# Units of 192 places for experts with an odd number of 64-row steps, and weights loaded group by group

## What was changed

It has five parts.

1. **Wide units.** The places of an expert are counted in steps of 64. An expert with an odd number of steps, three or more, gets one unit of 192 places; its other places, and all other experts, go to units of 128. Expert 0 always has a wide unit, and there are at least two wide ones and two others. The wide units come first. In one, the last 64 places have their rounded and their rest rows side by side in one stationary operand of 128 (`hu2`, `hid2`), so two products per contraction tile, with the rounded and with the rest weights, do what the three do for the first 128. The lower half of the result (rest rows) is copied up by ScalarE and added to the upper half by VectorE, then gated, multiplied and turned in a path of its own.
2. **Loads per group.** Each group but the half chunk's two has a load of its own into one of six buffers of 1 MiB, in the order in which the groups are used. Rows are 2 KB for gate and up, 1.5 KB or 1 KB for down. There are 19 loads a unit.
3. **The tables.** VectorE works out both kinds of units, where each place goes (25 columns of 128 rows instead of 16), and how many wide units there are.
4. **`y_rows`** has 26 units to be zeroed instead of 17; the result of a wide unit's last 64 places is stored on its own.
5. **Loops.** Every engine has the first (wide) unit in line, a loop over wide units and a loop over the others; ScalarE, VectorE and SyncE have the first unit after the wide ones in line too.

The core of the diff (tables, allocations and the last parts left out):

```diff
-RAWS, RING = 3, 4
-RAW_COLS, RING_COLS = 4 * SLAB, 4 * 4 * P
+RAWS, RING = 6, 4
+RAW_COLS, RING_COLS = 2 * SLAB, 4 * 4 * P
...
-                    def load(u, e, i, first=False):
...
+                    def load(u, e, g, first=False):
+                        chunk, k0, kn, ns = GROUPS_OF[g]
+                        if g in HALVES:
+                            sp.wait_ge(grp_split, u * NGRP + HALVES[1] + 1)
...
+                        slot, nth = raw_place(g)
                         if not first:
+                            freed = LOADED[LOADED.index(g) - RAWS]
+                            sp.wait_ge(grp_split, u * NGRP + (freed + 1 + (0 if nth == 0 else NGRP)))
+                        cols = slice(k0 * P, (k0 + kn) * P)
+                        if chunk < HALF_CHUNK:
+                            src = w_gu1[e, 4 * chunk:4 * chunk + ns, :, cols]
                         else:
+                            src = w_dn1[e, 4 * (chunk - D0):4 * (chunk - D0) + ns, :, cols]
+                        sp.dma_start(rawr[:, slot, 0:ns * kn * P].rearrange("p (n c) -> p n c", n=ns),
+                                     src.rearrange("n p c -> p n c")).then_inc(slot_in[slot], 16)
...
+                    def unit(u, after_wide):
+                        for g in range(NGRP):
+                            if g != HALVES[1]:
+                                load(u, e, g)
+                            if g == RAWS:
+                                if after_wide:
+                                    sp.wait_ge(y2_taken, u * 2 + 1)
+                                    sp.dma_start(y_rows[u, 0:OVER, :], yu2[0:OVER, :]).then_inc(y2_stored, 16)
+                                sp.wait_ge(y_taken, u * 2 + 2)
+                                sp.dma_start(y_rows[u + NE], yu[:, :]).then_inc(y_stored, 16)
...
+                    def lift_over(u, c):
+                        n = min(2, FT - 2 * c) * 2 * P
+                        act.wait_ge(made2, u * NCHUNK + (c + 1))
+                        nc.scalar.copy(sum2[0:OVER, 0:n], ps[OVER:CAP, over_bank(c), 0:n]).then_inc(over_up, 1)
+                    def gate_over(u, c):
+                        act.wait_ge(over_sum, u * NCHUNK + (c + 1))
+                        act.wait_ge(hid_turned, u * NCHUNK + (c + 2))
+                        nc.scalar.activation(sg2..., sum2..., ACT.Silu).then_inc(gated2, 1)
...
+                    def sum_over(u, c):
+                        dve.wait_ge(over_up, u * NCHUNK + (c + 1))
+                        v.tensor_tensor(sum2[0:OVER, 0:n], ps[0:OVER, over_bank(c), 0:n], sum2[0:OVER, 0:n], ALU.add
+                                        ).then_inc(over_sum, 1)
+                    def make_over(u, c):
+                        dve.wait_ge(gated2, u * NCHUNK + (c + 1))
+                        v.tensor_tensor(of, up, of, ALU.mult).then_inc(made2, 1)
...
+                def group_over(u, g):
+                    chunk, k0, kn, ns = GROUPS_OF[g]
...
+                    for kk in range(kn):
+                        k = k0 + kk
+                        for m, ring in enumerate((whr, wlr)):
+                            w = ring_group(ring, g)[:, kk].rearrange("p s c -> p (s c)")
+                            ins = mm(ps[:, over_bank(chunk), 0:ns * P], a[:, k, :], w, start=(k + m == 0),
+                                     stop=(k == last and m == 1))
...
+                def wide_unit(u, first=False):
+                    for g in range(NGRP):
+                        if g in (0, 2) and not first:
+                            pe.wait_ge(y2_taken, u * 2 + (g // 2))
+                        group(u, g)
+                        if first and g == 0:
+                            turn_over(16)
+                        group_over(u, g).then_inc(grp_used, 1)
+                        if g in TURN_AFTER:
+                            turn_hidden(u, TURN_AFTER[g], True)
+                        if g == TOKENS_AFTER:
+                            pe.wait_ge(hu_lo_ready, u + 1)
+                            pe.wait_ge(over_sum, u * NCHUNK + NCHUNK)
+                            turn_rows(u * 16 + 32)
+                        if g == OVER_AFTER:
+                            pe.wait_ge(hu_lo_ready, u + 2)
+                            turn_over(u * 16 + 32)
```

More of the change, by code:

```diff
@@ L44 @@
 CAP = P
-MAXU = (2 * T + NE * (CAP - 1)) // CAP
+OVER = CAP // 2
+MAXU = (2 * T + NE * (CAP - 1)) // CAP + 1
+NWIDE = 2
+NCOL = NE + MAXU
+NQ = 2 * T // OVER + 2
 SLAB = KT * P
@@ L110, with raw_place @@
 TURN_AFTER = {4: 0, 6: 1, 8: 2, 10: 3, 12: 4, 13: 5}
[L111 to L122, removed]
+TOKENS_AFTER, OVER_AFTER = 14, 17
+HALVES = (2 * HALF_CHUNK, 2 * HALF_CHUNK + 1)
+LOADED = [g for g in range(NGRP) if g not in HALVES]
+PER_SLOT = len(LOADED) // RAWS
+assert NGRP % RING == 0 and len(LOADED) % RAWS == 0
+def raw_place(g):
+    at = LOADED.index(g)
+    return at % RAWS, at // RAWS
 class Tally:
@@ L1015, in _ @@
                         take_y(1)
-                        body(u)
+                        body(u, wide)
+                    for g in range(RING):
+                        round_group(0, g)
+                    load_silu()
+                    rows_upper(1)
+                    body(0, True, True)
+                    act.wait_ge(table_ready, 1)
+                    n = act.value_load(units[0:1, 0:1], min_val=2 * NWIDE, max_val=MAXU)
+                    wide = act.value_load(units[0:1, MAXU + 2:MAXU + 3], min_val=NWIDE, max_val=NE)
+                    with act.Fori(1, wide) as u:
+                        unit(u, True, True)
+                    unit(wide, False, True)
+                    with act.Fori(wide + 1, n) as u:
+                        unit(u, False, False)
                     act.wait_ge(y_stored, n * 16 + 16)
                     act.wait_ge(grp_used, n * NGRP + 3)
-                    nc.scalar.copy(yu[:, 0:SEQ], ps[:, 2, :]).then_inc(y_end, 1)
+                    nc.scalar.copy(yu[:, 0:SEQ], ps[:, 2, :]).then_inc(y_taken, 1)
                     act.wait_ge(grp_used, n * NGRP + 4)
-                    nc.scalar.copy(yu[:, SEQ:D], ps[:, 3, :]).then_inc(y_end, 1)
+                    nc.scalar.copy(yu[:, SEQ:D], ps[:, 3, :]).then_inc(y_taken, 1)
                     def square(i):
@@ L1626, in _ @@
                     rows_rest(1)
-                    body(0)
+                    body(0, True, True)
                     coefficients(L, "post_ffn", 5, False)
                     dve.wait_ge(table_ready, 1)
-                    n = dve.value_load(units[0:1, 0:1], min_val=2, max_val=MAXU)
-                    with dve.Fori(1, n) as u:
-                        for g in range(RING):
-                            split_group(u, g)
-                        body(u)
+                    n = dve.value_load(units[0:1, 0:1], min_val=2 * NWIDE, max_val=MAXU)
+                    wide = dve.value_load(units[0:1, MAXU + 2:MAXU + 3], min_val=NWIDE, max_val=NE)
+                    with dve.Fori(1, wide) as u:
+                        unit(u, True, True)
+                    unit(wide, False, True)
+                    with dve.Fori(wide + 1, n) as u:
+                        unit(u, False, False)
                     for i, c in enumerate(LAST_ORDER):
@@ L1965, in turn_hidden @@
                                                   ident)
+                    if wide:
+                        pe.wait_ge(made2, u * NCHUNK + (c + 2))
+                        pe.sem_inc(issue_now, 1)
+                        for j in range(min(2, FT - 2 * c)):
+                            ins = nc.tensor.transpose(ps[:, 6 + c % 2, 2 * P + j * OVER:2 * P + (j + 1) * OVER],
+                                                      sg2[0:OVER, j * P:(j + 1) * P], ident[0:OVER, 0:OVER])
                     ins.then_inc(hid_turned, 1)
@@ L1970, in _, with unit @@
                 turn_rows(16)
-                def body(u):
+                def unit(u):
                     for g in range(NGRP):
-                        group(u, g)
+                        if g in (0, 2):
+                            pe.wait_ge(y2_taken, wide * 2 + (g // 2))
+                        group(u, g).then_inc(grp_used, 1)
                         if g in TURN_AFTER:
```

413 lines of the change are left out of this document (284 added, 129 removed).

## The program it belongs to

```python
def _moe_swiglu(h, router, wg, wu, wd):
    logits = jnp.einsum('bld,de->ble', h, router).astype(jnp.float32)
    probs = jax.nn.softmax(logits, axis=-1)
    top_p, top_i = lax.top_k(probs, TOP_K)                 # TOP_K = 2
    top_p = top_p / jnp.sum(top_p, axis=-1, keepdims=True)
    combine = jnp.sum(jax.nn.one_hot(top_i, N_EXPERTS) * top_p[..., None], axis=-2)
    out = jnp.zeros(h.shape, jnp.float32)
    for e in range(N_EXPERTS):                             # N_EXPERTS = 8
        ye = _swiglu(h, wg[e], wu[e], wd[e])               # 1024 -> 1408 -> 1024
        out = out + combine[..., e:e + 1] * ye
    return out
```

## Where the time went without the edit

| what | value |
|---|---|
| median of three runs | 2162.74 us |
| the profiled execution, its own time | 2165.82 us |
| its span in the trace | 2164.2 us |
| TensorE busy | 1996.9 us, 92% |
| VectorE busy | 1307.9 us, 60% |
| ScalarE busy | 930.6 us, 43% |
| GpSimd busy | 218.2 us, 10% |
| moved by DMA | 425.33 MB, mean 197 GB/s |

### Profiler output for the unedited kernel

The page is one execution under the profiler, slowest core; times in us unless marked ns, Lnnn a source line. Parts: engine busy times, 40 slices in busy tenths (PEclk is TensorE's granted clock), DMA queues, the critical chain, the costliest instruction groups (busy, mean ns, idle before and its releaser), DMA issues.

```text
span 2164.2 us, 36908 instructions
## 1 busy us (share of the span) xinstructions
PE 1996.9 (92%) x13526; PEld 1769.5 (82%) x13526; DVE 1307.9 (60%) x1769; ACT 930.6 (43%) x1077; POOL 218.2 (10%) x306
## 2 busy tenths in 40 slices
PE   5999999998999999969999999975999999999984
PEld 3888899996999999968889899964877777777773
DVE  3677666545332233246776665446888887888874
ACT  4332222535221222143322224444767766777664
POOL 3101122100000000001012221000000000000020
PEclk8999999999999999999999999987999999999996
DMA  9643334443343323227523433325899999988992
GB/s 331 224 149 123 117 110 135 141 167 118 126 136 123 111 87 94 82 89 269 173 89 127 136 126 111 114 87 194 314 362 363 357 364 362 360 340 342 351 365 93
DMA packets 117778, 425.33 MB, mean 197 GB/s; under 512 B 8544, under 2 KB 21280, under 8 KB 117200
## 3 DMA queue, kind: packets, MB, share of 16 engines
q1 hardware_dynamic: 92128, 327.30, 42.1%
q0 software_dynamic: 25584, 97.09, 12.4%
HBM read 392.48 MB, written 31.87 MB: 196 GB/s over the span
## 4 chain that ended last, share of the span: by engine, by line
PE 68%; DMA 10%; DVE 10%; issue 6%; ACT 5%; POOL 1%; DVEq 0%; ACTq 0%; POOLq 0%; SPq 0%
PE ps L1678 34%; PE ps L1686 16%; PE ps L1956 8%; DVE wlr L1580 5%; DMA rawr<-w_gu 4%; DMA rawr<-w_dn 4%; ACT whr L963 2%; PE ps L1709 2%; PE ps L1699 1%; PE ps L1835 1%; DMA adaw<-w_ada 1%; DVE xreg L1159 1%; PE ps L1838 1%; PE ps L1823 1%; PE ps L1836 1%
## 5 line engine op out<-in xcount | busy, mean ns | idle before, releaser
L1678 PE MATMUL ps<-h_hi,whi 128*128 128x272 f32 x2368 | 500.0, 292 | 17.1 <-DVE h_lo L1117 17.0
L1580 DVE TENSOR_TENSOR wlr<-rawr,whr 128x2048 fp32r<-128x2048 f32 (+2 forms) x216 | 426.7, 1990 | 120.5 <-ACT whr L963 117.6
L1678 PE MATMUL ps<-h_lo,whi 128*128 128x272 f32 x2368 | 492.9, 290 | 0.0
L963 ACT CAST whr<-rawr 128x2048 fp32r<-128x2048 f32 (+2 forms) x216 | 356.5, 1667 | 203.6 <-DMA rawr<-w_gu 73.8
L1678 PEld LDWEIGHTS ps<-h_hi,whi 128*128 128x128 f32 x2368 | 373.5, 189 | 63.8 <-issue 42.4
L1065 DVE TENSOR_TENSOR wlo<-raw,whi 128x1024 fp32r<-128x1024 f32 (+1 forms) x180 | 229.3, 1274 | 266.1 <-ACT whi L718 264.2
L1678 PEld LDWEIGHTS ps<-h_lo,whi 128*128 128x128 f32 x2368 | 373.8, 189 | 0.0
L718 ACT CAST whi<-raw 128x1024 fp32r<-128x1024 f32 (+1 forms) x180 | 193.6, 1075 | 361.5 <-PE ps L1686 361.5
L1686 PE MATMUL ps<-h_hi,wlo 128*128 128x272 f32 x2368 | 320.4, 287 | 0.0
L1686 PEld LDWEIGHTS ps<-h_hi,wlo 128*128 128x128 f32 x2368 | 306.1, 188 | 0.0
L1956 PE MATMUL ps<-whr,hu_hi 128*128 128x512 f32 (+1 forms) x576 | 221.4, 384 | 7.5 <-issue 4.9
(11 more groups left out here) (350 smaller groups left out, 2475.2 us busy)
## 6 DMA issues: line engine op xcount, KB each, us to landing
rawr<-w_gu SPq DMA_DIRECT2D x60, 2048.0 KB, 9.9
adaw<-w_ada POOLq DMA_DIRECT2D x48, 1024.0 KB, 8.5
rawr<-w_dn SPq DMA_DIRECT2D x24, 2048.0 KB, 10.7
raw<-w_mix SPq DMA_DIRECT2D x64, 512.0 KB, 3.6
raw<-w_gu SPq DMA_DIRECT2D x44, 512.0 KB, 3.5
rawr<-w_dn SPq DMA_DIRECT2D x12, 1536.0 KB, 11.8
raw<-w_out SPq DMA_DIRECT2D x32, 512.0 KB, 3.6
raw<-w_xbc SPq DMA_DIRECT2D x24, 512.0 KB, 4.2
```

What stands on the lines that cost most here:

```text
L963: nc.scalar.copy(ring_group(whr, g).rearrange("p k s c -> p s k c"), raw_group(g)).then_inc(grp_rounded, 1)
L1580: v.tensor_tensor(ring_group(wlr, g).rearrange("p k s c -> p s k c"), raw_group(g), ring_group(whr, g).bitcast(F32).rearrange("p k s c -> ...
L1678: mm(ps[:, 2 * s + half, 0:HALF], whi[:, s, k * P:(k + 1) * P], a[:, k, half * HALF:(half + 1) * HALF], start=(n < 2), stop=False)
```

## Timing with the edit

Change in run time: -3.3%.

The changed kernel takes 2091.09 us (median of four runs, 2088.26 to 2095.18) against 2163.48 for the kernel before in the same rounds. The ratio is 0.9668, with a 95% interval of 0.9647 to 0.9689, so it is 72 us faster; the forecast was 2089. The profiled execution took 2095.18 us, with a span of 2093.6.

What follows compares the result with a forecast made beforehand. TensorE and DMA limits lie close, the rest is load order. 3 x 81.3 + 6 x 48.9 + 3 + 2 = 542.3 against 619.1; with tables -73.8, giving 2089 us, range 2070 to 2118.

Steps and rivals of the forecast that it cites:

- Plain units: Units of 128 places: 48.9 us each, between 47.9 (all cover holds) and 51.6 (nothing gained).
- DMA's 47.4: Plain units with loads by group: DMA needs 47.4 us a unit, within 1% of TensorE's bound.
- rival C: Gate and up loads: half-row reads make the kernel slower, 2241 us at half of 390 GB/s; chance 0.03.
- D: Weight loads: each pays a fixed time, 91 us of DMA in every unit if in a row, 2371 us; chance 0.02.
- prediction's own signs of being wrong: Expert stage: plain units over 52 us, TensorE waiting for the last 64 places inside wide units, or under 370 GB/s with DMA full.
- Wide units: Units of 192 places: 80.5 us of TensorE work plus 0.8 for added waits, 81.3 us each.
- The seam: After a wide unit, TensorE waits for the last result's lower half to be summed: 0 to 0.5 us late.
- The turned tiles: TensorE in a wide unit: 2.1 us, and 2.1 us more for as many of half the width.
- rival B: Wide units: the last 64 places' path is one group late in each chunk, 12 us a unit, 2125 us; chance 0.06.
- First unit: After group 0: turning, rounding and subtracting the extra rows costs 3 us, once.
- Last unit: Result gathers (2.6 MB, 6 us of DMA) meet loads in the order of use: 2 us left.
- Tables: VectorE's chain to the first split gets longer, on the path: 3 us, between 1 and 5.

Runs made afterwards that it cites:

- The seam experiment: Changed kernel with ScalarE's copy and VectorE's sum of the first result half one group earlier; 2088.00 us, 0.9650 of the kernel before.
- old loads: Changed kernel with the kernel before's loads: nine a unit, three buffers of 2 MiB; 2111.79 us, 0.9779 of the kernel before.
- two products: Changed kernel with two products per contraction tile instead of three in units of 128 places; 2087.15 us, 0.9648 of the kernel before.

## Afterwards

### Why the prediction was right, step by step

**Units.** Three wide and six plain, as counted from the router: nine by the loads.

**Plain units: 48.9 forecast, 48.4 measured.** The hole that the earlier trace rows show at the end of a unit is gone. SP stores a result once a unit, 47.72 us apart in the middle of the plain units; below, the window between two stores:

```profile
1865.13 0.37 SPq L602 DMA_DIRECT2D y_rows<-yu  x1
...
1912.85 0.37 SPq L602 DMA_DIRECT2D y_rows<-yu  x1
...
1865.13:1912.85 47.72, 47.72 (x230) 39.42 (x229) 42.42 (x34) 36.69 (x35) 2.33 (x2) 1.00 1.05 383
```

There TensorE has no gap and DMA is full (share 1.05). DMA's 47.4 was right as well: with fewer products DMA took 47.3 us a unit. Between those stores gate and up loads (2 KB rows) move at 397 GB/s, down loads at 367:

```profile
1865.00:1870.00 5.00, 5.00 (x23) 4.09 (x22) 4.16 (x3) 3.98 (x3) 0.00 (x0) 1.00 1.05 397
...
1885.00:1890.00 5.00, 5.00 (x32) 4.37 (x31) 4.60 (x7) 3.48 (x6) 0.00 (x0) 1.00 1.07 367
```

So rival C falls: half rows move at no less than the 390 that the forecast put for rows of 2 KB. D falls with it: it needed 91 us a unit. The Trainium skill (DMA: Bandwidth & Descriptors, Anatomy of one DMA) gives about 2.0 us fixed for one transfer, measured on GpSimd's path. The loads here are SP's and queued, and the trace does not have such a time paid in turn: a plain unit takes 47.7 us, where the prediction's estimate from that page was 78.

One of the prediction's own signs of being wrong shows all the same: under 370 GB/s with DMA full, in the down loads. It was set too tight. The prediction's own rates for these loads, 377 and 351, make 372 together, and from store to store it is 383, where 18.36 MB in 47.4 us are 387.

**Wide units: 81.3 forecast, with 3 us once for the first; measured 88.0, 84.7 and 83.1.** This is the term that was mis-sized, by 9 us in all. Three things make up nearly all of it.

- The seam, "0 to 0.5 us late", was 1.84, 0.73 and 0.72 us:

```profile
1595.15 0.49 PE L2168 MATMUL ps<-whr,hu_hi 128*128 128x512 f32 x1 [1.84 <-DVE yu L1794]
...
1679.84 0.50 PE L2168 MATMUL ps<-whr,hu_hi 128*128 128x512 f32 x1 [0.73 <-DVE yu L1794]
```

  I had counted one split ahead of the sum. In truth two stand there, those of groups 0 and 1, and they come late: ScalarE's roundings of these groups stand behind the rounding of the turned extra rows, which comes only after group 17. On ScalarE and VectorE, at the second seam:

```profile
1672.01 0.59 ACT L1070 CAST hu<-ps 128x512 fp32r<-128x512 f32 x1 [4.05 <-PE ps L2138]
1672.49 3.71 ACT L1024 CAST whr<-rawr 128x2048 fp32r<-128x2048 f32 x2
1676.23 0.58 ACT L1074 COPY yu<-ps 64x512 f32<-64x512 f32 x1
...
1674.43 4.49 DVE L1730 TENSOR_TENSOR wlr<-rawr,whr 128x2048 fp32r<-128x2048 f32 x2 [1.11 <-ACT whr L1024]
1678.84 0.68 DVE L1794 TENSOR_TENSOR yu<-ps,yu 64x512 f32<-64x512 f32 x1
```

  At the first seam ScalarE starts these roundings another 1.00 us late, where it goes from the unit in line to the loop, and the wait is that much longer:

```profile
1587.79 3.71 ACT L1024 CAST whr<-rawr 128x2048 fp32r<-128x2048 f32 x2 [1.00 <-issue]
```

  The seam experiment takes one rounding and one split out from ahead of the sum, and the three waits go.

- The granted clock. The first 12 products, behind 5.2 us without work, took 4.40 us, where 12 at 0.231 are 2.77: 1.6 us more.

```profile
1507.15:1511.55 4.40, 4.40 (x12) 3.23 (x12) 0.00 (x0) 0.00 (x0) 0.00 (x0) 0.64 1.04 391
```

  The kernel before pays this too (60 products in 15.58 us, 13.9 at 0.231); it lay hidden in the 51.6, and the sum of products left it out. The 12 behind the first seam took 4.44 us (1595.15 to 1599.59), again some 1.7 more, but only in this trace (last section).

- The turned tiles. With the seam out a wide unit takes 82.2, not 80.5 us. Four turned tiles of a chunk stop the stream for 0.57 us, from 1619.94 to the next product, where I had put 0.44, and the product behind that one comes 0.11 us late:

```profile
1619.94 0.38 PE L2197 MATMUL ps<-cst,wreg 128*128 128x128 f32 x2
...
1620.25 0.33 PE L2203 MATMUL ps<-cst,wreg 64*128 64x64 f32 x2
1620.51 0.50 PE L2168 MATMUL ps<-whr,hu_hi 128*128 128x512 f32 x1
1620.85 0.40 PE L2168 MATMUL ps<-wlr,hu_hi 128*128 128x512 f32 x1
```

  Over all turned tiles of a unit (the third one of the seam version) that makes 5.5 us, where 4.2 were put: 1.3 of the 1.7.

Within a unit the path of the last 64 places is never late, but for the turn in the first unit, so rival B falls.

**First unit.** 3 us forecast, 2.05 measured (within the 88.0), from the turn to the next product in the chain of waits (start us, us, what):

```profile
1511.62 0.66 PE ps L2138 x8
1512.30 0.59 ACT hu L1070
1512.92 0.70 DVE hu L1788
1513.67 2.13 PE ps L2189 x8
```

**Last unit.** 2 us forecast, and about that measured. GpSimd issues the result gathers from 2016 to 2027 us, ScalarE waits 2.76 us for the down weights at 2033.74, and TensorE 1.98 us for the split behind them:

```profile
2037.06 0.50 PE L2168 MATMUL ps<-whr,hid_r_hi 128*128 128x512 f32 x1 [1.98 <-DVE wlr L1730]
```

In the two other traces of the changed kernel this wait is 2.1 and 2.0 us. It is part of the 290.32 us of the plain units, which without it are 48.1 us each.

**Tables.** 3 us forecast; from the first copy of the counts to the first split it is 17.72 us, against 15.38: 2.3.

```profile
1479.30 0.19 DVE L1599 COPY place<-ps 128x32 f32<-128x32 f32 x1 [0.20 <-PE ps L2116]
...
1497.02 8.90 DVE L1730 TENSOR_TENSOR wlr<-rawr,whr 128x2048 fp32r<-128x2048 f32 x4 [0.93 <-DVE ssq L1684]
```

The nine operations ahead of the counts did fit: the wait there is 0.20 instead of 1.15 us.

So wide units cost 9 us more than forecast, the plain ones (the last unit's 2 us with them) and the tables 6 less, and the total came out within 2 us of the forecast; that closeness is in part a cancellation, which is luck.

The lower end of the range, 2070, does not come out of its terms: 3 x 79.5 + 6 x 47.9 and 2 for the seams are 527.9 us, 14.4 less than the sum, so 2075, or 2073 with the tables at 1.

### What to carry to other kernels

Load weights in the order of use, in the piece that one step consumes, with as many buffers as cover every wait that stands in the load queue; here the changed kernel with three of them lost 36 us against the kernel before, where with six it won 72. Where rows are left over after whole tiles, put their rounded and rest parts side by side: five products instead of six, and one reading of the weights instead of two. Once TensorE and DMA end within 1 us of each other, little but what shortens both pays (a third of TensorE's products in the plain units was worth 4.5 us), and what is left is at the seams: write out what each engine has queued ahead of the one operation for which the next unit waits.

### What the runs showed of the hardware

A short stop of TensorE can cost more than itself, but does not each time. In the run with one product for the last 64 places it waited 3.22, 2.11 and 2.11 us ahead of three units. The 5 us behind each wait:

```profile
1581.20:1586.20 5.00, 4.96 (x15) 4.00 (x16) 4.71 (x3) 2.18 (x2) 0.00 (x0) 0.66 0.60 183
1652.00:1657.00 5.00, 4.95 (x15) 3.96 (x16) 4.72 (x3) 2.21 (x2) 0.00 (x0) 0.66 0.58 175
1722.90:1727.90 5.00, 5.00 (x22) 4.09 (x23) 4.67 (x3) 4.06 (x3) 0.00 (x0) 1.00 0.48 160
```

A mean of 0.66 is part at the lower level of 1.2 GHz and part at 2.4: 15 products in 5 us instead of 22. After the second wait of 2.11 us the clock fell, after the third, as long, it did not. In the result's profile it was 0.65 behind the wait of 1.84 us and 1.00 behind the one of 0.73. The third line is from the changed kernel's second trace, behind the same wait of 1.84 us:

```profile
1595.15:1600.00 4.85, 4.85 (x14) 3.85 (x15) 4.66 (x3) 2.14 (x2) 0.00 (x0) 0.65 0.53 165
1679.84:1684.80 4.96, 4.96 (x21) 4.05 (x22) 4.68 (x3) 2.82 (x4) 0.00 (x0) 1.00 0.54 164
...
1595.24:1600.24 5.00, 5.00 (x22) 4.07 (x23) 4.66 (x3) 2.21 (x3) 0.00 (x0) 1.00 0.57 168
```

That wait, of 1.83 or 1.84 us, stands in six traces (three of the changed kernel, and those with the old loads, three buffers and two products). In the five others the clock behind it was 1.00. The wait of 1.40 us in the first unit stands in eight: behind it the mean was 0.66 in two (one product for the last 64 places, old loads) and 1.00 in six. One of either:

```profile
1511.92:1516.92 5.00, 5.00 (x15) 3.99 (x16) 1.74 (x1) 1.90 (x1) 0.56 (x1) 0.66 0.75 270
...
1513.67:1518.67 5.00, 5.00 (x22) 4.09 (x23) 0.85 (x1) 1.90 (x1) 0.57 (x1) 1.00 0.91 331
```

So one trace does not tell what a stop of 1.4 to 2.1 us costs. The sum over the three wide units hardly shows it: 255.8, 255.5 and 255.4 us in the three traces of the changed kernel, since in the two without the fall at the seam the lower level lasted longer at the start (12 products in 5.39 us, not 4.40).
